# Hybrid attention and pooling layer on eight cores: halo keys rotated after they come back, widest group's rotary half on the upper partitions, other branches and first tiles

### What does this kernel compute?

```python
h = rms_norm(x, norm_gain)                       # x: (2, 4096, 2048)
q, k, v, z_attn, u_pool, z_pool, gates = split(h @ w_in)      # w_in: (2048, 16384)
q, k = rms_norm(q) * gain, rms_norm(k) * gain    # per head of 128
for g, (window, dilation) in enumerate(((128, 1), (512, 4), (2048, 16))):   # 8 heads each
    out[g], lse[g] = dilated_window_attention(rope(q[g]), rope(k[g]), v[g], window, dilation)
attn = sum(softmax(lse)[g] * out[g])             # rope turns the first 32 of 128 dims
y_attn = (attn * silu(z_attn)) @ w_branch_attn
pool   = (causal_mean(u_pool, 2|4|8|16) - u_pool) @ pool_maps * pool_scale
y_pool = (pool * silu(z_pool)) @ w_branch_pool
x + (sigmoid(gate_a) * y_attn + sigmoid(gate_p) * y_pool) @ w_out
```

### What was edited?

Six things are changed together. (1) Stage 1 no longer rotates the halo keys: they are stored normed only, and `load_k` in stage 2 rotates them in place when a head's keys are back, in pieces of at most `NX` columns (kind c: two of 1024 for each head). Their own small tables (`tabh`) and their loads go; the staging buffers `kst` are 6 for 3. (2) The projection columns of the third group are permuted so that its rotary dims lie on partitions 64 to 127 (`PERM2`), its tables lie there too, and each half has its own scratch `rotb`. (3) Kind a projects groups 0 and 1 of the first head together, piece by piece, while chunks arrive, on seven PSUM banks, which stage 2 splits only afterwards. (4) The order of the first weight loads against the loads of x is changed. (5) The branches on the kind are nested. (6) The model's matmul durations are changed.

```diff
-            for i in (2, 1, 0):
-                with eng.If(r == i):
-                    progs[i].run(ename, eng)
+            with eng.If(r != 0):
+                with eng.If(r == 2):
+                    progs[2].run(ename, eng)
+                with eng.If(r == 1):
+                    progs[1].run(ename, eng)
+            with eng.If(r == 0):
+                progs[0].run(ename, eng)
...
-    return n / 2400.0 + (0.002 if n >= 256 else 0.045)
+    return n / 2400.0 + (0.004 if n >= 192 else 0.032)
...
-        self.begin = {"c": 2.5, "b": 6.0, "a": 9.0}[name]
+        self.begin = {"c": 2.5, "b": 6.5, "a": 6.5}[name]
...
-    NXS, NKST = 8, 3
+    NXS, NKST = 8, 6
...
-        xs1, B_xs1, o = many("xt", 8, o_kS1, [128, 2 * kd.size[1]], F32)
+        xs1, B_xs1, o = many("xt", 5, o_k2, [128, 2 * kd.size[1]], F32)
...
-    if NH:
-        P_pp, P_sc, P_nd = Pool([0, 1, 2, 4, 5, 6, 7]), Pool([]), Pool([])
-    else:
-        P_pp, P_sc, P_nd = Pool([0, 1, 2]), Pool([4, 5]), Pool([6])
+    P_pp, P_sc, P_nd = Pool([0, 1, 2, 4, 5, 6, 7]), Pool([]), Pool([])
...
-            at_c = {0: (0, 2), 1: (0, 6), 4: (1, 2), 7: (2, 2)} if NH else {0: (0, 4), 2: (1, 5), 4: (2, 5)}
+            at_c = {0: (0, 0), 1: (0, 1), 4: (1, 0), 6: (2, 0)} if NH else {0: (0, 4), 4: (1, 4), 6: (2, 4)}
...
-                k = (2 if NH else 1) if c == 1 else (5 if NH else 3)
+                k = 2 if c == 1 else 4
...
-        yield from norm(i, m, C_KG, kst[ki][:, 0:m], B_kst[ki], raw=c == 0)
-        yield ("wait", E_tab[c])
-        ti = tabi[c]
-        yield from rope(P_rota, rota, B_rota, kst[ki][:, 0:m], B_kst[ki], m, tabh[ti], B_tabh[ti], 0)
-        tabuses[c][0] -= 1
-        if tabuses[c][0] == 0:
-            F.release(P_tabh, ti)
+        yield from norm(i, m, C_KH, kst[ki][:, 0:m], B_kst[ki], raw=c == 0)
...
+        yield ("wait", E_tabb[1])
+        w = 16 * HL
+        k = -(-w // NX)
+        for j in range(k):
+            a, b = w * j // k, w * (j + 1) // k
+            yield from rope(1, k2[i][:, a:b], B_k2[i], b - a, 2 * n_ + a)
         F.fire(E_hk[h])
...
-            for g in range(3):
-                K, Q, V = {}, {}, {}
-                yield from turns([keys(g, h, K), values(g, h, V), queries(g, h, Q)], not NH and (g, h) == (0, 0))
-                F.spawn(unit(g, h, K, Q, V), MID)
+            parts = [[0], [1], [2]] if NH or h else [[0, 1], [2]]
+            for gs in parts:
+                todo, units = [], []
+                for g in gs:
+                    K, Q, V = {}, {}, {}
+                    todo += [keys(g, h, K), values(g, h, V), queries(g, h, Q)]
+                    units.append((g, K, Q, V))
+                yield from turns(todo, len(gs) > 1)
+                if len(gs) > 1:
+                    split()
+                for g, K, Q, V in units:
+                    F.spawn(unit(g, h, K, Q, V), MID)
```

More of the change, by code:

```diff
@@ L25, with __init__ @@
 BQ, BK, BV, BZA, BU, BZP, BG = 0, 24, 48, 72, 80, 88, 96
-C_QG, C_KG, C_PS, C_BG, C_IC, C_GN = 0, 1, 2, 10, 42, 106
-NCST = 122
+C_QG, C_KG, C_PS, C_BG, C_IC, C_GN, C_QH, C_KH = 0, 1, 2, 10, 42, 106, 122, 123
+NCST = 124
 class Buf:
-    __slots__ = ("name", "w", "r", "lo", "hi", "live", "dead")
-    def __init__(self, name, lo=None, hi=None):
-        self.name = name
+    __slots__ = ("name", "w", "r", "lo", "hi", "live", "dead", "group")
+    def __init__(self, name, lo=None, hi=None, group=None):
+        self.name, self.group = name, group
         self.w = None
@@ L58, in __init__, with buf @@
         self.placed = []
-    def buf(self, name, lo=None, hi=None):
-        return Buf(name, lo, hi)
+    def buf(self, name, lo=None, hi=None, group=None):
+        return Buf(name, lo, hi, group)
     def _touch(self, b, extra):
@@ L68, in _touch @@
         for o in self.placed:
-            if o.lo < b.hi and b.lo < o.hi:
+            if o.lo < b.hi and b.lo < o.hi and (b.group is None or o.group != b.group):
                 o.dead = True
@@ L413, in __init__ @@
         self.nx = late + n
-        self.ntab = self.nx + 2 * n
+        self.ntab = max(self.nx + n, 2 * n + 16 * hl)
         self.masks = _masks(self)
@@ L424, in _masks @@
     cut = np.concatenate([0 * prev, cur, cur, prev], axis=1)
-    out = {"full": full, "cut": cut}
+    out = {"full": full}
+    if not kd.late:
+        out["cut"] = cut
     c = kd.n // 16
@@ L454 @@
 NTB = max(kd.ntab for kd in KINDS)
-NTH = max(kd.nh for kd in KINDS)
 MSKC = [list(kd.masks) for kd in KINDS]
@@ L468, in __init__ @@
         o = 0
-        for name, shape, dt in (("cst", [128, NCST + 6], F32), ("pshalf", [128, 8], F32), ("halfb", [128, 32], F32),
+        for name, shape, dt in (("cst", [128, NCST + 4], F32), ("pshalf", [128, 8], F32), ("halfb", [128, 32], F32),
                                 ("gsc", [128, 16], F32), ("ones", [128, 128], BF16), ("onesf", [128, 128], F32)):
@@ L492, in build_program @@
     T["msk"] = nc.dram_tensor("msk", [128, NMSK], BF16, kind="ExternalInput").ap()
-    T["tabh"] = nc.dram_tensor("tabh", [NTH, 64, 2, 512], BF16, kind="ExternalInput").ap()
-    T["tabb"] = nc.dram_tensor("tabb", [64, 2, NTB], BF16, kind="ExternalInput").ap()
+    T["tabb"] = nc.dram_tensor("tabb", [128, 2, NTB], BF16, kind="ExternalInput").ap()
     T["out"] = nc.dram_tensor("out", [16, 128, NOUT], F32, kind="ExternalOutput").ap()
@@ L547, in build_kind @@
     own, NX = kd.own, kd.nx
-    xc, wst, pm_d, cst_d, msk_d, tabh_d, tabb_d, out_d, k2d, v2d = (
-        T[k] for k in ("xc", "wst", "pm", "cst", "msk", "tabh", "tabb", "out", "k2d", "v2d"))
+    xc, wst, pm_d, cst_d, msk_d, tabb_d, out_d, k2d, v2d = (
+        T[k] for k in ("xc", "wst", "pm", "cst", "msk", "tabb", "out", "k2d", "v2d"))
     NCH = len(kd.size)
@@ L624, in build_kind @@
         vst, B_vst, o = many("vst", 3, o, [128, 768 if HL < 128 else 512], BF16)
-        rota, B_rota, o = many("rota", 1, o, [64, 512], BF16)
-        tabh, B_tabh, o = many("tabh", 3, o, [64, 2, 512], BF16)
         erow, B_erow, o = one("erow", o, [1, W0], BF16)
@@ L684, in early @@
         vT, B_vT, o = many("vT", 2, o, [128, VTW], BF16)
-        tabb, B_tabb, o = one("tabb", o, [64, 2, kd.ntab], BF16)
-        rotb, B_rotb, o = many("rotb", 1, o, [64, NX], BF16)
+        tabb, lo, hi = at("tabb", o, [128, 2, kd.ntab], BF16)
+        B_tabb = [S.buf(f"tabb{i}", lo, hi, "tabb") for i in range(2)]
+        o = up(hi)
+        rotb, lo, hi = at("rotb", o, [128, NX], BF16)
+        B_rotb = [S.buf(f"rotb{i}", lo, hi, "rotb") for i in range(2)]
+        o = up(hi)
         qS, B_qS, o = many("qS", 4, o, [128, n_], BF16)
@@ L715, in build_kind @@
         o = early(o)
-        o_dT = o
+        o = o_dT = max(o, up(o_pT + 16 * n_) + 32 * n_)
         o = part(1, part(0, o))
@@ L774, in build_kind @@
     P_aux = Pool([3])
-    if NH:
-        P_pp, P_sc, P_nd = Pool([0, 1, 2, 4, 5, 6, 7]), Pool([]), Pool([])
-    else:
-        P_pp, P_sc, P_nd = Pool([0, 1, 2]), Pool([4, 5]), Pool([6])
+    P_pp, P_sc, P_nd = Pool([0, 1, 2, 4, 5, 6, 7]), Pool([]), Pool([])
     P_sq, P_rr = Pool(range(2)), Pool(range(2))
-    P_kst, P_vst, P_rota, P_rotb = Pool(range(NKST)), Pool(range(3)), Pool(range(1)), Pool(range(1))
+    P_kst, P_vst, P_rotb = Pool(range(NKST)), Pool(range(3)), [Pool([0]), Pool([0])]
     P_qS, P_kS0, P_kS1, P_k2 = Pool(range(4)), Pool(range(2)), Pool(range(2)), Pool(range(2))
@@ L861, in build_kind @@
     CO = list(range(NCH)) if not NH else [0, 1, 2, 4, 3, 5] if NH == 4 else [0, 1, 2, 3, 5, 4, 6]
-    urgent = list(range(NCH)) if not NH else HALO
     xpos = {}
@@ L866, in build_kind @@
         for j in range(8):
-            if c == 1:
-                xpos[(c, j)] = NXS + j
-            else:
-                xpos[(c, j)] = at_ % NXS
-                at_ += 1
+            if NH:
+                xpos[(c, j)] = NXS + j if c == 1 else at_ % NXS
+                at_ += c != 1
+            else:
+                xpos[(c, j)] = (8 * c + j) % len(xs)
+    urgent = list(range(NCH)) if not NH else HALO
     def x_first():
@@ L1143, in norm, with rope @@
         F.release(P_pp, i)
[L1145 to L1151, removed]
+    def rope(hi, st, B_st, n, t0):
+        ri = yield ("acq", P_rotb[hi])
+        p = 64 * hi
+        Br, B_tab = B_rotb[hi], B_tabb[hi]
+        tc = lambda p0, p1: tabb[p0:p1, 0, t0:t0 + n]
+        ts = lambda p0, p1: tabb[p0:p1, 1, t0:t0 + n]
         d = dve_us(n, True)
         yield ("op", "dve", d, lambda v: v.tensor_tensor(
-            out=rb[0:32, 0:n], in0=st[32:64], in1=ts(32, 64), op=ALU.mult), [B_st, B_tab], [Br])
+            out=rotb[p:p + 32, 0:n], in0=st[p + 32:p + 64], in1=ts(p + 32, p + 64), op=ALU.mult), [B_st, B_tab], [Br])
         yield ("op", "dve", d, lambda v: v.tensor_tensor(
-            out=rb[32:64, 0:n], in0=st[0:32], in1=ts(0, 32), op=ALU.mult), [B_st, B_tab], [Br])
+            out=rotb[p + 32:p + 64, 0:n], in0=st[p:p + 32], in1=ts(p, p + 32), op=ALU.mult), [B_st, B_tab], [Br])
```

(66 more changed lines are left out.)

### What did one profiled run look like?

The page is one execution under the profiler, slowest core; times in us unless marked ns, Lnnn a source line. Parts: engine busy times, 40 slices in busy tenths (PEclk is TensorE's granted clock), DMA queues, the critical chain, the costliest instruction groups (busy, mean ns, idle before and its releaser), DMA issues.

```text
span 1506.7 us, 23424 instructions; the slowest of 8 cores (1501.0 to 1506.7 us)
## 1 busy us (share of the span) xinstructions
PE 1429.5 (95%) x7984; PEld 740.1 (49%) x7984; DVE 710.1 (47%) x1208; ACT 516.8 (34%) x921; POOL 94.9 (6%) x182
## 2 busy tenths in 40 slices
PE   4679799999999999999999999999999999999995
PEld 1446544445555555555555555544444444444442
DVE  4546888645546365554655463665222222222121
ACT  4325455344454454453544544421111111111000
POOL 0100000000000000000000000000000000000000
PEclk9889999999999999999999999999999999999998
DMA  8982356765746555655646444655555555555972
GB/s 207 204 205 61 113 148 154 157 120 70 111 71 101 77 92 77 93 96 81 105 69 112 69 75 75 93 84 82 98 83 82 82 82 82 82 84 96 214 202 77
DMA packets 103640, 160.71 MB, mean 107 GB/s; under 512 B 53520, under 2 KB 72208, under 8 KB 103504
## 3 DMA queue, kind: packets, MB, share of 16 engines
q0 software_dynamic: 25488, 92.81, 41.5%
q1 hardware_dynamic: 65824, 57.23, 15.4%
q10 hardware_dynamic: 12192, 8.98, 2.0%
HBM read 223.87 MB, written 16.12 MB: 159 GB/s over the span
## 4 chain that ended last, share of the span: by engine, by line
PE 87%; DVE 4%; DMA 3%; issue 2%; ACT 2%; ACTq 0%; DVEq 0%; SPq 0%; POOLq 0%
PE ps L1085 67%; PE ps L1925 7%; PE ps L1876 7%; DMA v2d<-s_cvst 2%; PE ps L1125 2%; PE ps L1588 2%; PE ps L1613 1%; PE ps L1616 1%; DMA s_cw<-wst 1%; DMA s_xs<-xc 1%; ACT s_crr L1137 1%; ACT s_crr L1133 1%; DVE s_cqS L1139 1%; PE ps L951 0%; PE ps L1784 0%
## 5 line engine op out<-in xcount | busy, mean ns | idle before, releaser
L1085 PE MATMUL ps<-s_chO,s_cw 128*128 128x480 bf16 (+1 forms) x4096 | 858.5, 363 | 0.0
L1085 PEld LDWEIGHTS ps<-s_chO,s_cw 128*128 128x128 bf16 x4096 | 400.0, 98 | 392.4
L1085 PE MATMUL ps<-s_chT,s_cw 128*128 128x512 bf16 (+1 forms) x1280 | 239.6, 347 | 28.1 <-DMA s_cw<-wst 22.4
L1085 PEld LDWEIGHTS ps<-s_chT,s_cw 128*128 128x128 bf16 x1280 | 127.4, 100 | 135.4 <-issue 44.2
L816 POOL DMA_DIRECT2D s_cw<-wst x176 | 93.0, 531 | 1342.4 <-PE ps L1085 1136.5
L1836 DVE SCALAR_TENSOR_TENSOR s_ctg<-s_ctg,ps 128x480 f32<-128x480 f32 (+1 forms) x64 | 41.3, 646 | 238.6 <-PE ps L1876 237.2
L1139 DVE SCALAR_TENSOR_TENSOR s_cqS<-ps,s_cst,s_crr 128x480 bf16<-128x480 f32 (+1 forms) x48 | 44.5, 927 | 192.5 <-ACT s_crr L1137 183.0
L1825 ACT ACTIVATE s_ctg<-ps,s_halfb 128x480 f32<-128x480 f32 x64 | 41.9, 655 | 258.1 <-PE ps L1085 258.1
L1122 ACT ACTIVATE s_csq<-ps 128x480 bf16<-128x480 f32 (+4 forms) x152 | 81.4, 535 | 138.1 <-PE ps L1085 133.9
L1133 ACT ACTIVATE s_crr<-ps 128x480 f32<-128x480 f32 (+4 forms) x152 | 81.5, 536 | 130.2 <-PE ps L1125 110.1
L1925 PE MATMUL ps<-s_cmT,s_cw 128*128 128x464 bf16 (+1 forms) x512 | 102.1, 362 | 0.0
(11 more groups left out here) (95 smaller groups left out, 1028.9 us busy)
## 6 DMA issues: line engine op xcount, KB each, us to landing
s_cw<-wst POOLq DMA_DIRECT2D x176, 512.0 KB, 5.9
s_xs<-xc SPq DMA_DIRECT2D x24, 512.0 KB, 10.6
s_ck<-k2d SPq DMA_DIRECT2D x8, 512.0 KB, 4.7
s_xs<-xc SPq DMA_DIRECT2D x8, 480.0 KB, 6.8
s_cxr<-xc SPq DMA_DIRECT2D x16, 240.0 KB, 5.3
out<-s_cob SPq DMA_DIRECT2D x16, 240.0 KB, 4.4
s_xs<-xc SPq DMA_DIRECT2D x8, 464.0 KB, 6.0
s_cxr<-xc SPq DMA_DIRECT2D x16, 232.0 KB, 6.4
```

The costliest lines, as they stand in the source:

```text
L1085: yield ("op", "pe", mm_us(n), lambda t, kc=kc, a=lhs(kc), b=rhs(kc): t.matmul(ps[i][:, 0:n], lhsT=a, rhs=b, start=(kc == 0), stop=(kc == ...
```

### How fast was the old version?

| | before |
|---|---|
| time, median (range) | 1512.13 us (1509.7 to 1512.47) |
| profiled execution: time, span of its slowest core | 1508.42 us, 1506.7 us |
| span of cores 0, 4 (kind a) | 1501.9, 1501.0 us |
| span of cores 1, 5 (kind b) | 1503.8, 1505.3 us |
| span of cores 2, 3, 6, 7 (kind c) | 1506.6, 1506.7, 1504.4, 1504.8 us |
| busy on core 3: PE, DVE, ACT | 1429.5, 710.1, 516.8 us |
| first matmul on core 0, core 1, core 3 | 35.98, 22.62, 22.40 us |
| PE busy of 25 us, core 0, in 25:50, 50:75, 75:100 | 9.76, 15.29, 15.13 us |
| PE busy of 50 us, core 1, in 150:200, and of 100 us in 200:300 | 39.56, 83.13 us |

### Faster or slower?

Faster: a run takes 0.6% less time than it did.

The changed kernel takes 1500.97 us (median of 6 runs, 1499.85 to 1505.87) against 1511.46 us before on the same chip: ratio 0.994, 95% interval 0.9923 to 0.9957.

A forecast was written before the change was run, and what follows sets the result against it. The prediction took PE's stream on the slowest core, kind c, to set the end: 1512 minus 7 plus 1 to 2 gives about 1506 us, with a range of 1498 to 1512.

The forecast's parts named there:

- Kind c still sets the end: Whole kernel: kind c stays slowest, at about 1506 us; kinds a and b, 1 to 5 us behind, must gain too.
- the 10 and 12 forecast: Kind a fills about 10 us of its idle time in 25:100; kind b, idle in 150:300, gains some 12 us.
- 6 to 7 us back in stage 1: Kind c, 256-column key pieces: without the rotations VectorE no longer limits 150:200, returning 6 to 7 us of idle and clock.
- ScalarE's part of the norm: Stage 1 key pieces on kind c: the norm's chain through ScalarE keeps the rest of 10 us idle and lost clock.
- The earlier weights only reorder that traffic: Before 100 us, where DMA is full and PE waits for it: the earlier weight loads merely change the traffic's order.
- The 1 us for the dropped tables: Before 100 us, on the full DMA: no longer loading the halo keys' small tables gives 1 us.
- 2 us given back in stage 2: Stage 2: halo rotations, 5.5 us a head, hide on VectorE except for queueing ahead of a unit, 2 us in all.
- The strongest way to the other side: Stage 2 halo rotations ahead of bank-freeing norms stop PE 1.5 us a head; early stalls move to ScalarE; 1516 us; slower: 0.16.

### Why was the prediction right in sum and off in its terms?

**The outcome and its main cause.** The kernel became 0.6% faster (ratio 0.994, 1501.0 against 1511.5 us) because on kind c, which sets the end, the rest of stage 1 after the first key norm fell from 206.4 to 190.7 us: PE's idle time there (core 3) went from 10 us to 0.1, and its busy time fell by 5 us with a granted clock of 0.99 instead of 0.97. Two parts of the change do this together. With three staging buffers for the keys instead of six, and all else as changed, the kernel took 1512.3 us, and this part 200.1 us; with the rotation back in stage 1 as well, 1523.6 us and 210.9 us. Neither of the two does it alone among the key pieces: in the 50 us from 150 us on, PE of core 3 was busy 38.6 us with both undone, 45.1 us with the rotation moved only, 46.7 us with six buffers only and 49.9 us with both. (As a whole, the kernel with six buffers and the rotation back took 1530.7 us, but with a stop of 14.1 us of another cause, so its total does not price the rotation.) The gain also hangs on the order that the changed kernel happened to get: with both parts and only the old model durations it took 1511.8 us, as is told below. Why both parts undone leave the middle part 4.5 us above the old kernel's stays open; the new model durations and the new load order are candidates, and no run isolates them.

**Kind c still sets the end: right.** Kinds a and b gained 19 to 28 us, more than the 10 and 12 forecast. A part of that was needed, as the prediction said: left where they were, at 1501 to 1505 us, they would now set the end, since kind c ends at 1499.8 us. The rest was to no avail: with kind a's double group taken back its cores went from 1483 to 1491 us and the time stayed (1503.8 us, a ratio to before of 0.9938 beside the changed kernel's 0.994).

**6 to 7 us back in stage 1: the mechanism was right, the size was not.** It measured 15.7 us. The prediction read the idle time of one 50 us window, took VectorE's time for its limit, and expected ScalarE's part of the norm to keep the rest. It left out the staging buffers, three to six, which stood in the diff: with the rotation moved and three buffers VectorE was busy the same 103 us and PE still stopped. The middle part was then 9.4 us longer (200.1 against 190.7); on core 3 some 5 us of that are idle time among the key pieces and 2.7 us one late stop behind value casts, which the buffers need not have caused. Nothing stayed with ScalarE in this part: PE's idle time was 0.1 us.

**"The earlier weights only reorder that traffic", 1 us gained: wrong.** The first key norm came 3.9 us later. x and the weights share one full DMA (a busy share of about 1.0 from 25 to 100 us); with the weights ahead PE starts at 19 instead of 22 us and then starves for x. With the old load order put back the norm came at 98.8 us instead of 103.3. The 1 us for the dropped tables no run isolates; with the rotation and its table loads back, the norm came 3.3 us later with three buffers and 1.7 us later with six.

**2 us given back in stage 2 because rotations queue ahead of units: right size, wrong cause.** Stage 2 to the end grew from 1199.9 to 1202.2 us, but with the rotation back in stage 1 it was 1203.1 us (mean of the four cores), and with only the old model durations put back, the halo rotations still in stage 2, 1200.5 us. The halo rotations hide: VectorE has 245 of 400 us busy there instead of 216. PE's waits for rotated queries did grow on core 3, from 3.3 to 6.1 us, but to 5.7 us without the halo rotations too. The order that the new durations fix goes with most of the 2 us.

**The sum.** Forecast -6: 7 us gained in all (its terms, 6 to 7 in stage 1 and 1 before 100 us, come to 7 or 8), and 1 to 2 given back; measured on kind c +3.9, -15.7 and +2.3, or -9.5. The gain in the middle part was over twice its forecast, and the loss at the start, forecast as a gain, took a part of it back. That 1501 lies inside the range, 3 us from its lower end, is in part luck. The strongest way to the other side, halo rotations that stop PE 1.5 us a head while the early stalls move to ScalarE, did not happen; but a kernel that differs from the changed one in the model's durations alone took 1511.8 us: a value cast that waits for its store then stood ahead of a square that PE's next matmul needs, and PE stopped for 10.5 us on core 3. That hazard was not in the prediction at all.

### What carries over to other kernels?

Before putting a stall down to the engine named as its releaser, count the buffers behind it: how long one is held (norm, work on it, store, landing) times the rate of pieces, against their number. No run here tried this count; what the runs show is that moving VectorE's work away left PE stopping with three buffers, and that it was full only with six. Work taken out of that hold, and more buffers, belong together. In a kernel whose order is fixed when it is built, an instruction that may wait for a store should not stand ahead of a short one that the busiest engine needs next: here it stopped that engine for 10.5 us, and the kernel with that order lost the whole gain. On a full DMA, what is loaded earlier makes something else later: here PE started 3.6 us earlier and the first key norm came 3.9 us later.

### What was not expected of the hardware?

How long a store took to land went with the traffic beside it far more than with its size. Issues on core 3 of the changed kernel, KB each and median us to landing, in 30:105 us and then in 105:150 us, each behind the traffic of its stretch:

```profile
DMA packets 7591, 16.35 MB, mean 218 GB/s; under 512 B 846, under 2 KB 3006, under 8 KB 7584
...
v2d<-s_cvst ACTq DMA_DIRECT2D x8, 128.0 KB, 8.2
v2d<-s_cvst ACTq DMA_DIRECT2D x9, 64.0 KB, 8.9
...
DMA packets 2066, 1.96 MB, mean 44 GB/s; under 512 B 226, under 2 KB 1906, under 8 KB 2063
...
v2d<-s_cvst ACTq DMA_DIRECT2D x7, 64.0 KB, 1.6
```

The same 64 KB take 8.9 us beside the loads of x and the weights and 1.6 us when the core moves 44 GB/s; 128 KB take no longer than 64 in the first stretch. With three value buffers casts wait for such stores before 104 us (5.3 us ahead of the norm that ends the stop of 13.8 us) and again at 250 to 270 us, where weights for stage 2 arrive. The Trainium skill, page "DMA: Bandwidth & Descriptors" (Queues, rings and completion order), says that each DMA engine takes turns between the queues that it has work for, packet by packet; that small stores wait beside large loads agrees with it, and no run here shows single packets.

Behind PE's stop of 10.5 us (old durations, core 3) the granted clock was 0.66 in 270:280 and 1.00 again in 280:290. At the end of the stop of 14.1 us (six buffers, rotation in stage 1) it was 0.50 in 280:290, the lower of the two levels 1.2 and 2.4 GHz, and 0.89 in 290:300. A stop thus costs more than its length: the same two matmuls took 1.88 us behind the stop of 10.5 us and 1.02 us in the changed kernel, where PE had not stopped:

```profile
257.63 1.02 PE L954 MATMUL ps<-s_cacc,s_onesf 128*128 128x464 f32 x2
```
